# A decoder layer on eight cores: the diagonal leaves the level products, GpSimd masks the gate sums, turns change places

### What is the reference?

```python
hq, hf, hi, hg, fq, fk, fv, ff = jnp.split(proj, SPLIT_POINTS, axis=-1)
# HGRN2, 4 heads of 128: S_t = diag(f_t) S_{t-1} + (1 - f_t) i_t^T ; o_t = S_t^T q_t
f = lb + (1.0 - lb) * sigmoid(f_pre)
a = einsum('bhtk,bhsk,bhtsk->bhts', qb, kb, decay)   # decay: causal exp of differences
# FoX, 8 heads of 64: attention with summed log gates, q and k normalised
c = cumsum(log_sigmoid(f_logit + f_bias))
s = einsum('bhqd,bhkd->bhqk', qb, kh) + (cb[..., :, None] - c[..., None, :])
p = softmax(where(kpos <= qpos, s, -inf)) ; o = einsum('bhqk,bhkd->bhqd', p, vh)
x = x + concat(o_a, o_b) @ w_out
x = x + relu(rms_norm(x) @ w_up)**2 @ w_down
```

### What was edited?

1. The diagonal's own matmul goes (L557). The queries of a level are written from one column earlier (`from_middle`), and the mask of each level keeps that column's diagonal element. The last key of a chunk has no level, so its product is made apart: an elementwise product on VectorE for each head (`dve_last_product`), one matmul with ones for all of them (`pe_last`) and one VectorE instruction that adds them (`dve_last`). The masks are built right after the constants at the kernel's start.
2. "Beyond" is no longer added on TensorE. GpSimd adds it to the first 128 columns of cb and of a second copy cb_own, which SP loads for each head (`mask_sums`, `load_own_sums`), and the scores wait for that on VectorE.
3. Keys are turned for two tiles at every odd tile instead of one at each tile.
4. The steps of the second pass are written in another order on TensorE, and with them some places on ScalarE, VectorE and GpSimd.

```diff
+        return ap.rearrange("p (n w) -> p n w", w=2 * w)[:, :, w - 1:2 * w]
+
...
     def flat(self, ap, h):
         return ap[:, h].rearrange("p c t -> p (c t)")
...
+        pool.wait_ge(self.mask_step, step)
+        for lvl in range(LV):
+            middles = (ap.rearrange("p (n w) -> p n w", w=128 >> lvl)[:, :, (64 >> lvl) - 1] for ap in (self.mask[:, lvl, :], self.c.ident[:]))
+            nc.gpsimd.tensor_copy(*middles).then_inc(self.mask_step, 1)
...
         self.nc.vector.tensor_scalar(self.k[:], self.flat(self.f, h), -1.0, 1.0, ALU.mult, ALU.add).then_inc(self.k_done, 1)
+        dve.wait_ge(self.k_done, h + 1)
+        self.dve_last_product(h)
         dve.wait_ge(self.b_done, h + 1)
...
-                dst, src, by = (self.halves(ap, lvl)[:, :, 1, :] for ap in (self.ql[:, lvl, :], self.flat(self.q, h), self.e[:, lvl, :]))
+                dst, src, by = (self.from_middle(ap, lvl) for ap in (self.ql[:, lvl, :], self.flat(self.q, h), self.e[:, lvl, :]))
...
-        self.nc.vector.tensor_tensor(self.masked[:], self.level_ps[:], self.mask[:], ALU.mult).then_inc(self.masked_done, 1)
+        self.nc.vector.tensor_tensor(self.masked[:], self.level_ps[:, 0:LV], self.mask[:], ALU.mult).then_inc(self.masked_done, 1)
...
+    def dve_last_product(self, h):
+
+        newest = (ap.rearrange("p (c t) -> p c t", t=P)[:, :, P - 1] for ap in (self.k[:], self.flat(self.q, h)))
+        self.nc.vector.tensor_tensor(self.last[:, h], *newest, ALU.mult).then_inc(self.last_done, 1)
+
+    def dve_last(self, dve):
+
+        dve.wait_ge(self.last_ready, 1)
+        dve.wait_ge(self.a_done, OWN * HH)
+        dst = self.c.within[:, :, :, P - 1]
+        self.nc.vector.scalar_tensor_tensor(dst, self.last_ps.rearrange("p (h c) -> p h c", h=HH), self.c.ident[:, P - 1:P], dst,
...
         for lvl in range(LV):
-            self.nc.tensor.matmul(self.level_ps[:, lvl, :], self.kl[:, lvl, t], self.ql[:, lvl, t], start=True, stop=True)
-        self.nc.tensor.matmul(self.level_ps[:, LV, :], self.k[:, t], self.q[:, h, chunk, :], start=True, stop=True).then_inc(self.a_ready, 1)
+            m = self.nc.tensor.matmul(self.level_ps[:, lvl, :], self.kl[:, lvl, t], self.ql[:, lvl, t], start=True, stop=True)
+        m.then_inc(self.a_ready, 1)
+
+    def pe_last(self, pe):
+
+        pe.wait_ge(self.last_done, HH)
+        self.nc.tensor.matmul(self.last_ps, self.c.ones[:], self.last[:].rearrange("p h c -> p (h c)"), start=True,
+                              stop=True).then_inc(self.last_ready, 1)
...
+    def turns_at(n):
+
+        if n >= LAST:
+            return (TURNS + n - 1,)
+        return (TURNS + n - 2, TURNS + n - 1) if n % 2 else ()
...
             tiles.load(sp, n + 2)
             load_tokens(n + 2)
-            store_turn(TURNS + n - 1)
+            for r in turns_at(n):
+                store_turn(r)
...
 
         constants()
+        within.masks(pool)
         for n in range(OWN):
...
-            if n == OWN + 1:
-                within.masks(pool)
 
...
+            for r in turns_at(n):
+                copy_turn(r)
             if part == 2:
...
+        dve.wait_ge(gl_pe, 1)
+        within.dve_last(dve)
...
             pe.wait_ge(gl_dve, 5)
-            nc.tensor.matmul(misc[:, 0:P], c.later[:], gate[:].rearrange("p h n -> p (h n)"), start=True, stop=False)
+            within.pe_last(pe)
+            nc.tensor.matmul(misc[:, 0:P], later[:], gate[:].rearrange("p h n -> p (h n)"), start=True, stop=False)
             nc.tensor.matmul(misc[:, 0:P], c.ones[:], sums_ex[:].rearrange("p h n -> p (h n)"), start=False, stop=True).then_inc(gl_pe, 1)
...
+    cb_own = sb("cb_own", [P, 1, BANK])
...
+        def load_own_sums(h):
+
+            if h >= 1:
+                sp.wait_ge(scored, PIECES * h)
+            sp.dma_start(cb_own[:], cum_in[h:h + 1, cols(OWN_PART)].partition_broadcast(P)).then_inc(own_loaded, 16)
+
...
+        def mask_sums(h):
+
+            for loaded, block in ((cb_loaded, cb[:, 0, 0:P]), (own_loaded, cb_own[:, 0, 0:P])):
+                pool.wait_ge(loaded, 16 * (h + 1))
+                nc.gpsimd.tensor_tensor(block, block, c.beyond[:], ALU.add).then_inc(sums_masked, 1)
+
         def decayed_key(s):
...
         for s in range(EARLIER):
             if s % 2 == 0:
+                mask_sums(s // 2)
+            decayed_key(s - 1)
+            if s % 2 == 0:
                 cut_values(s // 2)
-            decayed_key(s - 1)
             low_logs(s)
+        mask_sums(FH - 1)
         decayed_key(EARLIER - 1)
         cut_values(FH - 1)
...
-                    copy_out(h - 1)
                     forget(s)
                 log_forget(s)
                 if s == 0:
...
+                    copy_out(h - 1)
                 probs(h, 0)
...
-                    dve.wait_ge(cb_loaded, 16 * (h + 1))
+                    dve.wait_ge(sums_masked, OWN * h + 1)
                     dve.wait_ge(t_ready, PIECES * h)
                     dve.wait_ge(p_ready, 2 * h)
+                if r == BOTH:
+                    dve.wait_ge(sums_masked, OWN * (h + 1))
                 if r % PARTS:
...
-                nc.vector.tensor_tensor_reduce(out=probabilities(qt, at, end), in0=ring("score", h, r)[:], in1=cb[:, 0, at:end],
+                nc.vector.tensor_tensor_reduce(out=probabilities(qt, at, end), in0=ring("score", h, r)[:],
+                                               in1=cb_own[:, 0] if r == BOTH else cb[:, 0, at:end],
...
                 inputs(s)
                 score(h, 5)
                 carry_total(s)
             else:
+                if h >= 1:
+                    finish(h - 1)
                 low_probs(h, 0, 1)
                 if more and s > 1:
...
-                if r % PARTS == 0:
-                    nc.tensor.matmul(bank[:, 0:P], c.ident_r[:], c.beyond_r[:], start=False, stop=False)
...
-            if s > 2:
+            if s > 2 and s % 2 == 1:
                 half(HF, s, 0)
...
+                half(HF, 2, 0)
                 turn(0, 4, 5)
-                half(HF, 2, 0)
...
             elif s % 2 == 0:
-                values(h - 1, 4, 5)
                 if s == BETWEEN + 1:
                     total_between()
                 scores(h, 0, 1)
+                if s > 2:
+                    half(HF, s, 0)
                 half(HF, s, 1)
+                values(h - 1, 4, 5)
                 scores(h, 2, 3)
-                fold(h - 1)
                 half(HI, s, 0)
                 scores(h, 4, 5)
                 sums(s - 1)
                 half(HI, s, 1)
             else:
+                fold(h - 1)
                 turn(h, 0, 1)
                 half(HF, s, 1)
                 values(h, 0, 1)
@@ -2003,8 +2070,12 @@
                 half(HI, s, 0)
                 values(h, 2, 3)
                 sums(s - 1)
-                turn(h, 4, 5)
-                half(HI, s, 1)
+                if s == EARLIER - 1:
+                    turn(h, 4, 5)
+                    half(HI, s, 1)
+                else:
+                    half(HI, s, 1)
+                    turn(h, 4, 5)
```

More of the change, by code:

```diff
@@ L100 @@
 PARTS = S // BANK
+LAST_AT = 2 * P
 WARMING = 24
@@ L164, in __init__ @@
         self.ident, self.ident_r = sb("ident", [P, P]), sb("ident_r", [P, P], F32R)
-        self.later, self.later_r = sb("later", [P, P]), sb("later_r", [P, P], F32R)
+        self.later_r = sb("later_r", [P, P], F32R)
         self.ones = sb("ones", [P, P])
         self.carry_r = sb("carry_r", [P, P], F32R)
-        self.beyond, self.beyond_r = sb("beyond", [P, P]), sb("beyond_r", [P, P], F32R)
+        self.beyond = sb("beyond", [P, P])
         self.neg_half = sb("neg_half", [P, FH])
@@ L385, with __init__ @@
     FIRST, SECOND = range(4), range(4, LV + 1)
-    def __init__(self, nc, c, ctx, arena, level_ps, small_ps, kdt):
+    MASKED = range(1, LV)
+    def __init__(self, nc, c, ctx, arena, level_ps, small_ps, last_ps, kdt, last):
         def sem(name):
@@ L392, in sb @@
             return arena.put("r_" + name, shape)
-        self.nc, self.c, self.level_ps, self.small_ps, self.kdt = nc, c, level_ps, small_ps, kdt
+        self.nc, self.c, self.level_ps, self.small_ps, self.last_ps, self.kdt, self.last = nc, c, level_ps, small_ps, last_ps, kdt, last
+        self.last_done, self.last_ready = sem("last_done"), sem("last_ready")
         self.q, self.f = sb("q", [P, HH, OWN, P]), sb("f", [P, HH, OWN, P])
@@ L429, in masks @@
         pool.wait_ge(self.mask_step, 1)
-        for lvl in range(1, LV):
+        for lvl in self.MASKED:
             w2 = 128 >> lvl
@@ L606, in first_pass @@
     kdt = arena.late("p_kdt", [P, HH, P])
-    within = WithinOwn(nc, c, ctx, arena, level_ps, small_ps, kdt)
+    misc = c.banks[:, VALUE_BANKS[LAST][1]]
+    within = WithinOwn(nc, c, ctx, arena, level_ps, small_ps, misc[:, LAST_AT:LAST_AT + HH * OWN], kdt,
+                       arena.late("p_last", [P, HH, OWN]))
     ff_hi_at, ff_lo_at = (w[SLOT[FV]][:, :, BANK:BANK + FH] for w in (c.w_hi, c.w_lo))
@@ L613, in first_pass @@
```

(23 more changed lines are left out.)

23 lines of the change are left out of this document (14 added, 9 removed).

### What does the profiler show before the change?

One profiled execution on the slowest core, in us unless ns is written; L12 is line 12 of the kernel. 1 busy time (PEld: TensorE's weight loads), 2 busy tenths in 40 slices (PEclk: granted clock), 3 DMA queues, 4 the chain that ended last, 5 costly groups with the idle time before them and its releaser, 6 DMA issues.

```text
span 743.9 us, 11493 instructions; the slowest of 8 cores (739.8 to 743.9 us)
## 1 busy us (share of the span) xinstructions
PE 736.4 (99%) x4445; PEld 646.6 (87%) x4445; DVE 449.4 (60%) x721; ACT 397.1 (53%) x589; POOL 162.2 (22%) x200
## 2 busy tenths in 40 slices
PE   9998999999999999999999999999999999999998
PEld 8887999999999888888888888888889899988996
DVE  4688656766675584564654545466876676564531
ACT  4685534444432365765757575667645665354330
POOL 1022547535252302223131323131400000000000
PEclk9999999999999999999999999999999999999999
DMA  8986665353444397465607052624246666654511
GB/s 238 277 242 175 155 229 186 119 189 103 145 154 136 109 300 205 132 185 170 183 30 212 29 156 53 161 60 163 104 143 199 225 227 226 226 170 170 185 42 56
DMA packets 57973, 120.32 MB, mean 162 GB/s; under 512 B 4032, under 2 KB 32960, under 8 KB 56000
## 3 DMA queue, kind: packets, MB, share of 16 engines
q1 hardware_dynamic: 57920, 119.59, 52.4%
HBM read 104.83 MB, written 14.75 MB: 161 GB/s over the span
## 4 chain that ended last, share of the span: by engine, by line
PE 89%; DMA 4%; DVE 4%; SPq 1%; issue 1%; ACT 1%; POOL 0%; DVEq 0%
PE banks L117 20%; PE banks L119 19%; PE banks L118 19%; PE banks L1936 4%; PE banks L1935 4%; PE banks L1933 4%; PE banks L1834 3%; DMA raw<-in_weights 3%; PE banks L1848 2%; DVE w_lo L282 2%; PE banks L556 2%; PE banks L1822 2%; PE banks L1825 2%; PE banks L1855 2%; PE banks L1801 2%; DMA r_spare<-in_weights 2%
## 5 line engine op out<-in xcount | busy, mean ns | idle before, releaser
L117 PE MATMUL banks<-w_hi,x_hi 128*128 128x512 f32 (+1 forms) x632 | 226.0, 358 | 2.1 <-DVE w_lo L282 2.1
L119 PE MATMUL banks<-w_hi,x_lo 128*128 128x512 f32 (+1 forms) x632 | 222.1, 351 | 0.0
L118 PE MATMUL banks<-w_lo,x_hi 128*128 128x512 f32 (+1 forms) x632 | 221.9, 351 | 0.0
L117 PEld LDWEIGHTS banks<-w_hi,x_hi 128*128 128x128 f32 x632 | 119.9, 190 | 17.7 <-issue 2.3
L119 PEld LDWEIGHTS banks<-w_hi,x_lo 128*128 128x128 f32 x632 | 119.8, 190 | 17.0
L118 PEld LDWEIGHTS banks<-w_lo,x_hi 128*128 128x128 f32 x632 | 120.0, 190 | 15.3
L277 DVE TENSOR_TENSOR w_lo<-raw,w_hi 128x1024 fp32r<-128x1024 f32 x48 | 56.6, 1221 | 20.2 <-ACT w_hi L262 19.9
L262 ACT CAST w_hi<-raw 128x1024 fp32r<-128x1024 f32 x48 | 47.8, 1047 | 21.2 <-PE banks L119 11.0
L328 ACT CAST x_hi<-x_raw 128x1024 fp32r<-128x1024 f32 x30 | 31.4, 1047 | 37.2 <-PE banks L119 36.5
L332 DVE TENSOR_TENSOR x_lo<-x_raw,x_hi 128x1024 fp32r<-128x1024 f32 x30 | 43.8, 1461 | 4.7 <-ACT x_hi L328 4.7
L282 DVE SCALAR_TENSOR_TENSOR w_lo<-raw,w,w_hi 128x512 fp32r<-128x512 f32 x56 | 38.9, 747 | 12.4 <-ACT w_hi L267 8.6
(11 more groups left out here) (254 smaller groups left out, 1635.3 us busy)
## 6 DMA issues: line engine op xcount, KB each, us to landing
raw<-in_weights SPq DMA_DIRECT2D x99, 512.0 KB, 5.5
x_raw<-in_x_t SPq DMA_DIRECT2D x30, 512.0 KB, 4.8
p_x_tok<-in_x_tok SPq DMA_DIRECT2D x16, 512.0 KB, 5.4
keys<-p_turned SPq DMA_DIRECT2D x16, 512.0 KB, 3.7
a_cb<-gate_sums SPq DMA_DIRECT2D x8, 1024.0 KB, 6.3
kst<-keys SPq DMA_DIRECT2D x14, 512.0 KB, 6.2
values<-p_v_stage SPq DMA_DIRECT2D x16, 256.0 KB, 3.0
a_v_raw<-values SPq DMA_DIRECT2D x4, 1024.0 KB, 10.2
```

Source lines behind the costliest of these rows:

```text
L117: nc.tensor.matmul(out, l_hi, r_hi, start=first, stop=False)
L118: nc.tensor.matmul(out, l_hi, r_lo, start=False, stop=False)
L119: return nc.tensor.matmul(out, l_lo, r_hi, start=False, stop=last)
```

### How fast was the old version?

| | us |
|---|---|
| median of three runs (744.93 to 745.54) | 745.22 |
| the profiled execution | 745.57 |
| its span on core 6, the slowest (others 739.8 to 742.3) | 743.9 |
| TensorE busy | 736.4 |
| VectorE, ScalarE, GpSimd busy | 449.4, 397.1, 162.2 |

### What was expected?

A full TensorE (736.4 of 743.9 us) was taken to bound the kernel. 745.57 − 1.78 + 0.24 − 1.76 − 0.24 + 0.42 + 0.30 = 742.75, less 0.35: 742.4 us, range 741.0 to 744.5.

### Did it help?

The kernel needs nearly the same time, 0.39% less.

The changed kernel takes 742.13 us, the median of 11 runs (741.13 to 744.01), against 745.22 before (11 runs, 744.52 to 746.93). The ratio is 0.9961 with a 95% interval of 0.9953 to 0.9969: 3.1 us less, where 742.4 was forecast.

The account below looks back on a forecast made before the run.

Parts of the forecast that it names:

- The diagonal's 1.78: Own-chunk products on TensorE: 16 records of L557 go at a step of 0.111 us each, −1.78 us.
- the newest key's 0.24: The added FP32 matmul for each chunk's last key on TensorE: two records at 0.12 us, +0.24 (0.12 to 0.26).
- The mask's 1.76: Score pieces on TensorE: 16 records adding "beyond" go at 0.11 us each, −1.76 us.
- The wait before the sums of step 8: TensorE's 0.24 us wait for ScalarE's total goes, as 1.4 us of values come in between: −0.24 us.
- counted nothing for seven heads: GpSimd's additions replacing the mask cost 0 at 7 of 8 heads, covered by the HI half ahead of the scores.
- The second place: Start of even steps: score 1 waits for VectorE's low part of piece 4, 0.07 us at 6 steps, +0.42 (0 to 3.0).
- the rival with waits of 0.4: Score banks come late at each even step, 0.4 us at 6 steps, 2.4 instead of 0.42: 744.4 us; chance 0.15.
- The third place: Scores of head 7: two GpSimd additions collide with VectorE's weight split, +0.3 us (0 to 0.9).
- The lock as a rival: GpSimd's exclusive port lock against VectorE costs its full 0.9 us at head 7: 743.0 us; chance 0.15.
- The clock rival: TensorE's clock falls during gather, fold and turn at odd steps, 1.7 us at each of 6: 752.6 us; chance 0.07.
- The correction of 0.35: The profiled execution took 745.57 us, 0.35 above the median of 745.22; the 0.35 was taken off the sum's end.

Follow-up runs that it names:

- e2_mask: The kernel before with only the mask's part: GpSimd adds it to the sums, old order of the steps; 743.56 us, ratio 0.9975.
- e6_turn45: The changed kernel with the turn of pieces 4 and 5 put back ahead of the odd steps' last HI half; ratio 1.0019 to the kernel before.
- e4_mask7: The changed kernel with head 7's two GpSimd additions moved to the start of step 13; 742.42 us, ratio 0.996.
- e7_both: The kernel of e4_mask7 with VectorE making the low parts of pieces 4 and 5 ahead of the log's row; ratio 0.9988.
- e9_after: The changed kernel as it is, run again on another experiment's chip for direct comparison; 741.53 us, ratio 0.9951.

### Why was the prediction right, and where it was off?

The forecast of 742.4 lies 0.3 above the median, and each large term of the sum held. The diagonal's 1.78 was 1.79 and the newest key's 0.24 was 0.22, though as 0.12 for its two records and 0.10 for the slower step behind it. The mask's 1.76 was 1.78 (e2_mask) and 1.83 gross. By the 81 ns of the Trainium skill's page "TensorE: Matmul & The Clock Gate", section "Back-to-back issue gap", the two would have been an estimated 2.6 us; the rows (0.112 a record, 1.79 over 16) were the better price. The wait before the sums of step 8 went, with 1.1 us of slack where 1.4 was reckoned.

The gross 1.76 counted nothing for seven heads, and that came out by another cover than the one named. The additions were to be done long before VectorE's first score of a head; at heads 1 to 6 VectorE waits for them instead, 8.3 us in all. What keeps this from TensorE are the HF products and the values that the new order puts between the second and the third score, not the HI half ahead of the scores. That was luck in the working: in e2_mask, with the old order, VectorE waits for an addition once on one core, 0.4 us.

The second place, the start of the even steps, was right in mechanism and in the size of one wait (0.07), but it counted 6 steps. Four showed it, 0.28 instead of 0.42: at head 4 the total's eight records stand before the scores, and at head 1 no wait shows, for which no run names the reason. How close the rival with waits of 0.4 lay, e6_turn45 shows: one place of the turn lies between 0.07 and 0.94.

The third place, head 7, had the right sum (0.33 for 0.30) for a reason that was only partly right. The collision with GpSimd is 0.21 (e4_mask7). The rest is an error in the mask's term: I counted 16 steps as earned, and the one at head 7 was not, because VectorE sets that time. The lock as a rival at its full 0.9 fell: beside the addition of 2.12 us VectorE's split, which started at the same 510.44, took its plain 1.20, and the other addition cost VectorE 0.22. So GpSimd was held longer than VectorE here, and the page "SBUF — State Buffer" of the Trainium skill ("Who interferes with whom") fits with that: who has the port blocks the other. Rows 12 alone did not tell which side would hold it.

The clock rival fell for the change: the rows at 334.50 and 322.40 stand at 1.00. A stretch of 0.50 came behind the wait of 1.4 us in e7_both, on some cores and not on others; behind the rows of short matmuls here none came.

The correction of 0.35 for the profiled execution was the weakest step. The time is that of the slowest core, whose late transfers change between executions: the changed kernel's own profiled execution was 1.9 above its median. The terms add up to 2.82 less, against 2.74 on the undisturbed cores and 3.09 in the medians; that the slowest cores moved with the others was luck as far as the sum goes, since no term was about them.

### What carries over to other kernels?

Where an engine is full, price a removed instruction by its step to the next start, and then look for the places just behind it where that engine waits for something that comes at a time of its own: there the removed step is not earned. When a piece of work is moved away from a buffer's release, what was hidden behind it has to be covered again in the same move. For terms below 1 us compare cores that no late transfer touched, group by group, since the slowest of eight hides them.

### What did the runs show that was not expected?

In nearly every execution one core of each neighbouring pair (0 and 1, 2 and 3, 4 and 5, 6 and 7) is some 2.2 us behind the other, and which one changes from execution to execution. The first four cores of e9_after's profiled execution:

```profile
core 0: 739.4 us, clock 0.999
core 1: 736.9 us, clock 1.000
core 2: 739.7 us, clock 1.000
core 3: 737.5 us, clock 1.000
```

Over the executions that were compared the median difference inside a pair is 2.2 us after (17 executions) and 2.2 to 2.5 before, and it is above 1 us in 97% of the pairs or more. In this execution the late core 2 could start on its tokens 3 us after core 3 (ScalarE, core 2, then core 3), both released by the same kind of transfer:

```profile
101.44 1.06 ACT L819 ACTIVATE p_x_tok<-p_x_tok 128x1024 f32<-128x1024 f32 x1 [11.79 <-DMA p_x_tok<-in_x_tok]
...
98.47 1.06 ACT L819 ACTIVATE p_x_tok<-p_x_tok 128x1024 f32<-128x1024 f32 x1 [9.15 <-DMA p_x_tok<-in_x_tok]
```

That the two of a pair share something that serves one of them later is only argued from this; no run here takes it apart.
